# Final stage of a decoder step: a gather buffer for each tile, sums written over the residual rows, roots two tiles behind, and one branch around the further blocks

**Trace summary.** The page is one execution under the profiler, slowest core; times in us unless marked ns, Lnnn a source line. Parts: engine busy times, 40 slices in busy tenths (PEclk is TensorE's granted clock), DMA queues, the critical chain, the costliest instruction groups (busy, mean ns, idle before and its releaser), DMA issues. The chain is left out here.

```text
span 1050.8 us, 14271 instructions
## 1 busy us (share of the span) xinstructions
PE 909.5 (87%) x4955; PEld 716.5 (68%) x4955; DVE 607.8 (58%) x1037; ACT 500.9 (48%) x861; POOL 235.7 (22%) x300
## 2 busy tenths in 40 slices
PE   4899999999999999958969999499999999999700
PEld 3799887887788778835658665377777777777400
DVE  4504432352326332757555326778999899889457
ACT  4523434334433434344312111558888888888312
POOL 1102322222322322323222211211011110100075
PEclk9999999999999999979989998689999999999955
DMA  8123123222131113270253433989999999999685
GB/s 258 39 84 96 63 71 91 75 86 72 57 108 54 46 33 102 76 252 11 57 179 120 155 106 124 359 321 387 388 395 390 393 387 386 394 397 355 250 288 200
DMA packets 90859, 202.33 MB, mean 193 GB/s; under 512 B 11839, under 2 KB 53631, under 8 KB 82598
## 3 DMA queue, kind: packets, MB, share of 16 engines
q1 hardware_dynamic: 80302, 168.40, 45.1%
q0 software_dynamic: 5984, 17.18, 4.8%
q10 hardware_dynamic: 4504, 15.85, 4.0%
HBM read 167.00 MB, written 38.41 MB: 195 GB/s over the span
## 5 line engine op out<-in xcount | busy, mean ns | idle before, releaser
L993 PE MATMUL pj<-n_hi,w_hi 128*128 128x350 f32 (+1 forms) x576 | 198.5, 345 | 3.6 <-DVE n_lo L1313 3.6
L993 PE MATMUL pj<-n_lo,w_hi 128*128 128x350 f32 (+1 forms) x576 | 188.3, 327 | 0.0
L993 PE MATMUL pj<-n_hi,w_lo 128*128 128x350 f32 (+1 forms) x576 | 187.5, 325 | 0.0
L1896 DVE TENSOR_TENSOR e_lo<-e_raw,e_hig 128x2048 fp32r<-128x2048 f32 x64 | 145.9, 2282 | 0.0
L993 PEld LDWEIGHTS pj<-n_hi,w_hi 128*128 128x128 f32 x576 | 109.4, 190 | 32.4 <-issue 30.6
L1275 DVE CUSTOM_DVE_ANT_0 sc<-pj,strip 128x512 f32<-128x512 f32 (+5 forms) x120 | 61.0, 544 | 118.9 <-PE pj L1059 77.4
L1892 ACT ACTIVATE e_hig<-e_raw 128x2048 fp32r<-128x2048 f32 x64 | 122.5, 1918 | 8.0 <-DMA e_raw<-in_w_up 7.6
L993 PEld LDWEIGHTS pj<-n_lo,w_hi 128*128 128x128 f32 x576 | 109.8, 191 | 0.6
L993 PEld LDWEIGHTS pj<-n_hi,w_lo 128*128 128x128 f32 x576 | 109.7, 190 | 0.7 <-issue 0.6
L1944 PE MATMUL pj<-e_hig,xT_hi 128*96 128x512 f32 x256 | 105.3, 411 | 0.0
L1944 PE MATMUL pj<-e_hig,xT_lo 128*96 128x512 f32 x256 | 101.8, 398 | 0.0
(11 more groups left out here) (267 smaller groups left out, 1629.1 us busy)
## 6 DMA issues: line engine op xcount, KB each, us to landing
e_raw<-in_w_up SPq DMA_DIRECT2D x32, 1024.0 KB, 15.2
e_raw<-in_w_gate SPq DMA_DIRECT2D x32, 1024.0 KB, 17.7
e_raw<-in_w_down SPq DMA_DIRECT2D x32, 1024.0 KB, 19.8
w_raw<-in_w_in SPq DMA_DIRECT2D x24, 512.0 KB, 4.1
expert_rows<-yo ACTq DMA_DIRECT2D x32, 384.0 KB, 7.9
expert_rows<-logits SPq DMA_DIRECT2D x22, 384.0 KB, 4.6
wo_raw<-in_w_out SPq DMA_DIRECT2D x8, 512.0 KB, 5.0
k_page<-in_cache_k SPq DMA_DIRECT2D x16, 256.0 KB, 3.8
```

Of the source, the lines that this page charges most:

```text
L993: ins = pe.matmul(pj[g % 2][:, 0:tn], ws[w][:, P * k:P * (k + 1)], x[:, k, t0:t0 + tn], start=(m == 0), stop=(m == 23))
L1896: eng.tensor_tensor(e_lo[r][:, q, :], e_raw[r][:, q, :], e_hi(par, q).bitcast(F32), ALU.subtract).then_inc(s_lo[q], 1)
```

**Timings so far.**

- time, median of 3 runs: 1054.77 us (1054.36 to 1057.62)
- the profiled execution: time / span: 1052.6 us / 1050.8 us
- TensorE busy: 909.5 us (87%)
- VectorE busy: 607.8 us (58%)
- ScalarE busy: 500.9 us (48%)
- GpSimd busy: 235.7 us (22%)
- last store of expert rows issued: 994.00 us
- first / last gather of the final stage issued: 998.34 / 1030.46 us

**Task.**

```python
h = x + mix @ w_out
y = h + hier_moe(rmsnorm(h, norm_ffn), ...)
# hier_moe: for the two experts e of a token:
#   hdn = silu(xt @ w_gate[e]) * (xt @ w_up[e])
#   y  += comb[:, e:e+1] * (hdn @ w_down[e])
y_prompt = rmsnorm(xp, norm_final)[:, N_META:]
y_sample = rmsnorm(xs, norm_final)
```

**Modification.** The test against the number of further blocks is made once, around the loop. Each of the nine tiles has a pair of gather buffers of its own; gathers no longer wait for sums. The sums and the scaled rows are written over the residual rows (`f_h`), where they had buffers (`f_o`) of their own. The root of a tile is taken after the gathers of the second tile behind it (before: of the fourth), and the norm follows the sums of the second tile behind it (before: the next). Three of the new buffers lie where weights of the expert stage were, so GpSimd also waits until ScalarE is through the further blocks. Some semaphores are reused.

```diff
             eng.wait_ge(s_slots, 2)
             extra = eng.value_load(xlist[0:1, XB:XB + 1], min_val=0, max_val=XB)
-            with eng.Fori(0, XB) as x:
-                with eng.If(x < extra):
+            with eng.If(extra > 0):
+                with eng.Fori(0, XB) as x:
                     body(NE + x, RD - 1, 1, x)
...
             more_blocks(act, body)
+            act.sem_inc(s_more, 1)
...
-        f_y = at("f_y", [P, RF, 2, D], F32, r0 + 24576)
-        f_o = at("f_o", [P, RF, D], F32, r0 + 57344)
+        f_y = [at(f"f_y{i}", [P, 2, D], F32, r0 + 24576 + 8192 * i if i < 6 else r_o + 8192 * (i - 6)) for i in range(NT)]
...
+        LR = 2
...
         def pool_f(pool, did):
             pool.wait_ge(s_ally, 1)
+            pool.wait_ge(s_more, 2)
...
             for i in range(NT):
                 M = ROWS[i]
-                if i >= RF:
-                    pool.wait_ge(s_fs, 2 * (i - RF + 1))
                 for c in range(2):
-                    pool.indirect_dma_start(f_y[0:M, i % RF, c, :], None, y_dram,
-                                            bass.IndirectOffsetOnAxis(ap=addr[0:M, NT * c + i:NT * c + i + 1], axis=0)).then_inc(s_fy[i % RF], 16)
-                if i >= RF:
-                    root(i - RF)
-            for i in range(NT - RF, NT):
+                    pool.indirect_dma_start(f_y[i][0:M, c, :], None, y_dram,
+                                            bass.IndirectOffsetOnAxis(ap=addr[0:M, NT * c + i:NT * c + i + 1], axis=0)).then_inc(s_fy[i], 16)
+                if i >= LR:
+                    root(i - LR)
+            for i in range(NT - LR, NT):
                 root(i)
...
             for i in range(NT):
                 M, r = ROWS[i], i % RF
                 dve.wait_ge(s_fh[r], FH0 + 16 * len(range(r, NT, RF)))
-                dve.wait_ge(s_fy[r], 32 * (i // RF + 1))
-                if i >= RF:
-                    dve.wait_ge(s_fout[r], 16 * (i // RF))
+                dve.wait_ge(s_fy[i], 32)
                 for c in range(2):
-                    dve.scalar_tensor_tensor(f_o[0:M, r, :], f_y[0:M, r, c, :], gate_w[0:M, c, i:i + 1], (f_h[i][0:M, :], f_o[0:M, r, :])[c],
+                    dve.scalar_tensor_tensor(f_h[i][0:M, :], f_y[i][0:M, c, :], gate_w[0:M, c, i:i + 1], f_h[i][0:M, :],
                                              ALU.mult, ALU.add).then_inc(s_fs, 1)
                     if c == 0:
                         dve.wait_ge(s_fs, 2 * i + 1)
-                if i >= 1:
-                    norm(i - 1)
-            norm(NT - 1)
+                if i >= LR:
+                    norm(i - LR)
+            for i in range(NT - LR, NT):
+                norm(i)
```

More of the change, by code:

```diff
@@ L1850, in step_kernel @@
         s_ally = sem("s_ally")
-        s_turn = sem("s_turn")
+        s_turn = s_gsb
+        s_more = s_lexp
         xb = [tp[0], tp[1]]
@@ L2149, in step_kernel @@
         FH0 = 16 * DEC * PAGES // 2
-        s_fy = [sem(f"s_fy{i}") for i in range(RF)]
+        s_fy = [sem(f"s_fy{i}") for i in range(NT)]
+        LR = 2
         s_fs = sem("s_fs")
@@ L2154, in step_kernel @@
         s_fn = sem("s_fn")
-        s_fout = [sem(f"s_fout{i}") for i in range(RF)]
+        s_fout = s_wo[0:RF]
+        FO0 = 16
         def final_loads(sp):
@@ L2166, in out @@
                 sp.wait_ge(s_fn, i + 1)
-                r = i % RF
+                r, o = i % RF, f_h[i]
                 y = O["y_prompt"][0]
                 if i == 0:
-                    sp.dma_start(y[0:P - META], f_o[META:P, r, :]).then_inc(s_fout[r], 16)
+                    sp.dma_start(y[0:P - META], o[META:P, :]).then_inc(s_fout[r], 16)
                 elif i < NT - 1:
-                    sp.dma_start(y[P * i - META:P * (i + 1) - META], f_o[:, r, :]).then_inc(s_fout[r], 16)
+                    sp.dma_start(y[P * i - META:P * (i + 1) - META], o[:]).then_inc(s_fout[r], 16)
                 else:
-                    sp.dma_start(y[P * i - META:SEQ], f_o[0:TAIL, r, :]).then_inc(s_fout[r], 16)
-                    sp.dma_start(O["y_sample"].rearrange("b t d -> (b t) d"), f_o[TAIL:TAIL + DEC, r, :]).then_inc(s_fout[r], 16)
+                    sp.dma_start(y[P * i - META:SEQ], o[0:TAIL, :]).then_inc(s_fout[r], 16)
+                    sp.dma_start(O["y_sample"].rearrange("b t d -> (b t) d"), o[TAIL:TAIL + DEC, :]).then_inc(s_fout[r], 16)
             for i in range(NT):
@@ L2180, in sp_f @@
                 tiles = len(range(r, NT, RF))
-                sp.wait_ge(s_fout[r], 16 * (tiles + (r == (NT - 1) % RF)))
+                sp.wait_ge(s_fout[r], FO0 + 16 * (tiles + (r == (NT - 1) % RF)))
             for s, v in ((s_kout, 48 * H), (s_vout, 48 * H), (s_cout, 48)):
@@ L2213, in act_f @@
                     act.wait_ge(s_fq, i)
-                act.activation(f_junk[0:M, :], f_o[0:M, i % RF, :], ACT.Square, accum_out=fst[0:M, i % RF, 0:1]).then_inc(s_fq, 1)
+                act.activation(f_junk[0:M, :], f_h[i][0:M, :], ACT.Square, accum_out=fst[0:M, i % RF, 0:1]).then_inc(s_fq, 1)
         def dve_f(dve, did):
@@ L2223, in norm @@
                 dve.wait_ge(s_fr, i + 1)
-                dve.scalar_tensor_tensor(f_o[0:M, r, :], f_o[0:M, r, :], fst[0:M, r, 2:3], g_fin[0:M, :], ALU.mult, ALU.mult).then_inc(s_fn, 1)
+                dve.scalar_tensor_tensor(f_h[i][0:M, :], f_h[i][0:M, :], fst[0:M, r, 2:3], g_fin[0:M, :], ALU.mult, ALU.mult).then_inc(s_fn, 1)
             for i in range(NT):
```

**Outcome.** Run time stayed within half a per cent, up by 0.28%.

| | before | after |
|---|---|---|
| time, median of 20 runs each | 1053.79 us | 1056.53 us |
| ratio, 95% interval | | 1.0028 (1.0017 to 1.0039) |
| the profiled execution: time / span | 1052.6 / 1050.8 us | 1059.97 / 1058.1 us |
| last store of expert rows issued | 994.00 us | 997.13 us |
| first gather issued | 998.34 us | 1001.38 us |

The kernel became slower by 0.28%. The spans of the two profiled executions differ by 7.3 us, of which 3.1 us lie ahead of the last store, where the change has nothing to do (the starts of that store in the six profiles of this study lie between 994.0 and 997.1 us). So the stage is compared by its own length, from the first gather to the end of the last norm: 4.3 us longer.

What follows compares the result with a forecast made beforehand. The exchange between VectorE and GpSimd was to bound the last stage: six steps of 4.7 to 5.2 us from about 1010, last norm at 1045 to 1048 (before 1047.66). About 1.5 us gain gave 1053.0 us, range 1047.8 to 1056.5.

Steps and rivals of the forecast that it cites:

- a last norm that ends at 1039.3: Strongest way to a shorter time: VectorE nearly without idle from 1004.0, ending 35.3 us later; kernel about 1047 us.
- eight gathers said to leave beside an idle VectorE: Old kernel's last 50 us: eight gathers issued while VectorE idled; now only about five, thirteen falling among its operations.
- The early start of VectorE: Without the empty loop's 16.71 us, VectorE's first sum starts about 1004.0 instead of 1007.54, 3.5 us earlier.
- GpSimd's pace: Two gathers and a root take 4.7 to 5.2 us, held by VectorE; six steps from about 1010 end near 1040.
- The landing of the gathers: Each sum of a later tile waits for a gather issued only two roots ahead, at least 4.2 us.
- After the root of tile 6: End of the stage: after six steps ending near 1040, last sums, two norms and a root end at 1045 to 1048.
- The likeliest case: Most of VectorE's early start is given back, leaving about 1.5 us of gain; within 0.3% had chance 0.50.

**Why the prediction was wrong.**

The forecast was a gain of about 1.5 us, to 1053.0 us, with a range up to 1056.5; measured was a loss of 0.28% (interval 0.17 to 0.39%), to 1056.53 us. That the time stayed within 0.3%, to which half the chance was given, does not bear out the working: the stage, from the first gather to the end of the last norm, was to take 47 to 50 us and took 53.6. (Some figures of the prediction are loose by up to 0.6 us: 1054.77, the median that it started from, less 1.5 is 1053.3, and a last norm that ends at 1039.3 would give 1046.4, not 1047. Of the eight gathers said to leave beside an idle VectorE the eighth, at 1007.08, left among its gate operations.)

**The main cause.** GpSimd issues the gathers and takes the roots in one queue. With roots two tiles behind, where they had been four, the root of tile 0 stands ahead of the seventh gather; it waits for VectorE's sums and ScalarE's squares, so that gather left 13.1 us after the first instead of 7.5, and the DMA engines were 10% busy for 3.9 us in a part of the stage where they had been 90% busy. The same holds further on: the gathers of tile 6 stand behind the root of tile 3, which waits for the gathers of tile 3 to land. From the first gather to the last it took 37.9 us, before the change 32.1. With the roots alone put back to four behind, the stage from the first gather to the last norm fell from 53.6 to 46.5 us, and the kernel ran at 0.9969 of the time before (0.9953 to 0.9984). With the roots two behind as the only change to the old kernel, its stage grew from 49.3 to 56.7 us and it ran at 1.0051 (1.0030 to 1.0071). The lead that was lost is worth 7 us; the rest of the change, the branch, the nine pairs of buffers, the sums in place and norms two behind, is worth 2.8 us of the stage (49.3 less 46.5). The difference is the 4.3 us by which the stage grew.

**The early start of VectorE: right in kind, too large.** It was put at 3.5 us, with the first sum 5.7 us after the first gather. The empty loop's 16.71 us did go (1.19 us are left), but the first pair landed later, and the first sum came 6.6 us after the first gather, against 9.2 before: 2.6 us. With the one branch as the only change to the old kernel, the stage became 1.7 us shorter.

**GpSimd's pace: the mean came out, by luck.** A step of two gathers and a root was put at 4.7 to 5.2 us, built from GpSimd operations that wait for a running VectorE operation, and six steps were to end some 41.7 us after the first gather. From the end of the first root (1014.26) to that of the seventh (1042.71) it was 4.74 us a step, and it ended 41.3 us after the first gather. But the first root ended 12.9 us after the first gather, not about 11.7, and single steps took 3.35 to 7.80 us: 3.35 where VectorE stood idle, and 7.80 (1021.73 to 1029.53) in the step whose root waited for the late gathers of tile 3. What was to set the pace, GpSimd's operations held up by VectorE, cost no more than before: its busy time in the stage was 33.6 us, before 34.3.

That GpSimd's operations can wait for VectorE is in the trace of the old kernel: a gather that takes 0.94 us beside an idle VectorE took 2.02 when it began during a norm. The Trainium skill, "SBUF — State Buffer", section "SBUF: two separate sides", says that a GpSimd operation which reads SBUF and a VectorE operation with two SBUF inputs exclude each other for the whole of an operation. For GpSimd's waiting these rows agree with it; VectorE's sums and norms kept their 1.28 us beside GpSimd's operations, so a wait of VectorE is not shown here.

**The landing of the gathers: the step that failed.** The prediction saw that each sum of a later tile would wait for a gather issued only two roots ahead. It put that wait at "at least 4.2 us", and the forecast went on with about that, the shortest of the old trace, though the same row gave a median of 6.2. Measured in the changed kernel, from the issue of a tile's second gather to its first sum, were 5.4 us for the first pair, 6.4 for tile 3, 6.5 for tile 6 and 8.4 for tile 7. The landings themselves had not grown (median 6.2 us before, 6.0 after; longest 8.1 and 8.3). In the old kernel the sums of tiles 3 to 8 came 11 to 13 us after the second gather, so nobody waited for a landing; with the shorter lead VectorE waited 12.2 us for landings after the first pair's. So VectorE began the sums of tile 7 only 42.9 us after the first gather, with four sums and four norms still to come, one after the other. After the root of tile 6 the stage was to need 5 to 8 us more and needed 12.3. The last norm ended 53.6 us after the first gather. An estimate from these rows: had the gathers of tiles 6 and 7 landed 4.2 us after the same issues, the sums of tile 7 would have begun at 1040.1 instead of 1044.31, and the stage, with the measured 10.7 us from there to its end, would have taken 49.4 us, within the forecast.

Part of the long landings is the stores of finished rows on the same DMA engines: with the stores of seven tiles left out of the changed kernel no gather took over 6.3 us and the stage was 50.2 us.

The Trainium skill, "DMA: Bandwidth & Descriptors", section "Anatomy of one DMA — SWDGE (gpsimd) path", gives a transfer from GpSimd as about 2.0 us plus its bytes over 436 GB/s. For one gather of 512 KB that is, as an estimate from this figure of the Trainium skill, 3.2 us. The medians here, 6.0 to 6.2 us with several gathers and stores in flight, are longer, and the measurement decides.

**The likeliest case.** That most of the early start would be given back was too little: all of it was given back, and the stage grew by 4.3 us besides. What stays open is the difference between the stages of the two profiled executions (4.3 us) and the medians (2.7 us). The profiled execution of the changed kernel, at 1059.97 us, was one of its longest; that of the kernel before, at 1052.6 us, lay under its median.

**What to carry to other kernels.**

Where one engine both issues transfers and does small work that depends on their results, the place of that work in its queue sets how far the transfers run ahead: count the transfers ahead of the first dependent wait, and don't shorten that lead when buffers become plentiful. More buffers help only as far as the order of the queue lets them be filled. In a sum over a stage that the DMA engines fill to nine tenths, take the landing time under load, not the shortest in the trace.

**What the runs showed of the hardware.**

The first six gathers left 1.25 us apart, about 0.94 us each, for 512 KB: about 420 GB/s asked for. The DMA engines moved 311 to 395 GB/s in full stretches of the stage. After the pause of 3.9 us they moved 318 GB/s for 11.1 us, no more than the 320 of the old kernel's steady part: the pause was not won back there.

Small work on GpSimd is dear beside a busy VectorE: the power on one column took 0.56 us with VectorE idle and up to 1.63 us with VectorE at work.
